# Delta-rule block inverse on one Trainium2 core: level blocks packed into column tiles, products of the neighbouring chunks moved between the two products of a level

## Chip, core and metric

The kernel runs on one core of one Trainium2 chip, as one launch. The metric is the device time of the whole program in microseconds (us). TensorE (PE), VectorE (DVE), ScalarE (ACT) and GpSimd (POOL) each run their own instruction stream in order, and wait for each other through semaphores; SyncE (SP) issues the loads. All data is fp32; a plain fp32 product appears as two passes on TensorE.

## What is computed

A two-layer encoder over 16 meta tokens and 1024 tokens of width 1024: a gated DeltaNet mixer and a SwiGLU block, then stick-breaking attention and another SwiGLU block. Only the DeltaNet mixer's chunk loop is touched by the change. For each of 8 heads and each chunk:

```python
diff = G[..., :, None] - G[..., None, :]
decay = jnp.where(incl, jnp.exp(jnp.where(incl, diff, 0.0)), 0.0)
kk = jnp.einsum('bhnid,bhnjd->bhnij', k, k)
lower = jnp.eye(CHUNK) + jnp.where(strict, beta[..., :, None] * decay * kk, 0.0)
rhs = jnp.concatenate([beta[..., None] * v, (beta * jnp.exp(G))[..., None] * k], axis=-1)
sol = lax.linalg.triangular_solve(lower, rhs, left_side=True, lower=True, unit_diagonal=True)
...
def step(S, inp):
    u = u_b - w_c @ S
    o = qd @ S + a_c @ u
    S = S * jnp.exp(gl) + kd.T @ u
```

The kernel uses chunks of 104 tokens (ten of them, 1040 = 16 + 1024) and replaces the triangular solve by a product with the explicit inverse of `lower`.

## The kernel before

The program runs in phases: the input projection (32 column blocks), the chunk loop of the delta rule, the output projection, SwiGLU, the K/V and Q projections, attention, the output projection and SwiGLU. The chunk loop is a software pipeline written out by hand. An iteration `c` holds three chunks: the "head" `h = c + 1` (key norms, key products, decays, the first mask), the "levels" of chunk `c` (the inverse), and the "tail" `t = c - 1` (state, solve, outputs, gating). Each engine's function runs the same loop, `for c in range(-1, NC + 1)` and in it `for v in range(LEVELS - 1)`, six slots, and the order of the calls in it is the order of its instructions. The 8 heads are two groups `g` of `HG = 4`; a group's operands lie side by side, 4 x 104 = `GW` = 416 columns.

The inverse is made by doubling. `NT` (VectorE, `scores`) holds the negated strict part, transposed, and GpSimd's `mask(c, k, g)` cuts out of it, by the constant `lvl[:, k]`, the blocks that lie below the diagonal blocks of level k, into one of three slots of `LT`. `U` starts as the first mask plus the identity (`first_mask` on GpSimd, `first_u` on VectorE). At each level v from 0 to 5: `level_t` (L1815; L1791 for the first, `first_t`) transposes U on TensorE, ScalarE copies the result from PSUM to `T` (`copy_t`, L938); `level_x` (L1799) multiplies LT and T, ScalarE copies to `Xs` (`copy_x`, L933); `level_u` (L1808) multiplies Xs and U, and VectorE adds the result to U (`add_u`, L1359). Each of these is four full 104 x 104 products for a group, although most of a level's blocks are empty. Bank `2 * g` of PSUM (`PS`) takes the transposes and X, bank `2 * g + 1` takes the result of `level_u`.

On TensorE a slot runs: the products ahead of X (`from_state` L1827 in slot 0, `key_sums` L1732 in slot 1, `to_state` L1858 in slot 2, `key_products` L1768 in slot 3, `turned` L1782/L1784 in slots 4 and 5), then X of both groups, U of both groups, then a second set (`solved` L1835 in slot 0, `outputs` L1845 in slot 1, `key_sums` in slot 2, `output_sums` L1866 in slot 3, `key_products` in slot 4, `first_t` in slot 5), then T. This text calls both sets fillers. Some need results of ScalarE: the key sums of slot 2 write banks that `result` (ScalarE, L946 and L947: `osq` and `o`) must have read, the output sums of slot 3 a bank that the Ln of `norms` (L881, `rr`) reads, the key products of slot 4 banks that the Ln of `result_norm` (L954, `ro`) reads. On VectorE `residue` (L1367) stands behind `gated` (L1386, L1389) of the last result, and the solve needs it.

Of the kernel before, what the change touches and what calls it, by code (L numbers as in the profile page):

```python
# [30 lines left out]
LTB = 3  # L31
# [94 lines left out]
def trunk(nc, x, meta_tokens, gdn_norm_g, gdn_w_in, gdn_conv_w, gdn_a_log, gdn_dt_bias, gdn_onorm_g,  # L126
# [17 lines left out]
    with ctx:  # L144
# [125 lines left out]
        with ExitStack() as a:  # L270
# [14 lines left out]
            LT = pair("LT", [C, LTB, GW])  # L285
# [7 lines left out]
            T = pair("T", [C, GW])  # L293
            Xs = pair("Xs", [C, GW])
# [43 lines left out]
        for n in ("ss kk tr x xu ut ks up op sp oss rn eg dec vt xc tc oc orn dm kn nt att u1 u kd r us snew on "  # L338
                  "sq m0 lt qk sm2").split():
            cs[n] = [sem(f"c_{n}{g}") for g in range(2)]  # L340
# [3 lines left out]
        def by_head(t):  # L344

            return t.rearrange("p (h j) -> p h j", h=HG)

# [237 lines left out]
        def _(pool):  # L585
# [69 lines left out]
            for g in range(2):  # L655
                pool.memset(S[g][:, :], 0.0).then_inc(c_s0, 1)

            def mask(c, k, g):
# [3 lines left out]
                if k > 3:  # L662
                    pool.wait_ge(cs["x"][g], 6 * c + k - 3)
                elif c:
                    pool.wait_ge(cs["x"][g], 6 * c + k - 3)
                pool.tensor_tensor(by_head(LT[g][:, (k - 1) % LTB, :]), by_head(NT[c % 2][g][:, :]),  # L666
                                   lvl[:, k, :].unsqueeze(1).broadcast_to([C, HG, C]), ALU.mult).then_inc(cs["lt"][g], 1)
# [18 lines left out]
            def fade(t, g):  # L686
# [5 lines left out]
                else:  # L692
                    pool.wait_ge(c_s0, 2)
# [128 lines left out]
        def _(act):  # L822
# [107 lines left out]
            def copy_x(c, v, g):  # L930

                act.wait_ge(cs["x"][g], 6 * c + v + 1)
                act.activation(Xs[g][:, :], PS[0:C, 2 * g, 0:GW], ACT.Copy).then_inc(cs["xc"][g], 1)  # L933

            def copy_t(c, v, g):

                act.wait_ge(cs["ut"][g], 6 * c + v + 2)
                act.activation(T[g][:, :], PS[0:C, 2 * g, 0:GW], ACT.Copy).then_inc(cs["tc"][g], 1)  # L938

# [28 lines left out]
            for c in range(-1, NC + 1):  # L968
                levels, t, h = 0 <= c < NC, c - 1, c + 1
                tail, head = 0 <= t, h < NC  # L970
                for v in range(LEVELS - 1):
                    if levels:
                        copy_x(c, v, 0)
                        copy_x(c, v, 1)
                    if v == 0 and head:
# [28 lines left out]
                    if v == 5 and head:  # L1004
                        values(h, 1)
                        copy_t(h, -1, 0)
                        copy_t(h, -1, 1)
                    if levels and v < LEVELS - 2:
                        copy_t(c, v, 0)
                        copy_t(c, v, 1)  # L1010
# [179 lines left out]
        def _(dve):  # L1190
# [117 lines left out]
            dve.wait_ge(mm_chunk, P_GO.mm0)  # L1308

# [39 lines left out]
            def first_u(h, g):  # L1349

                dve.wait_ge(cs["m0"][g], h + 1)
                u3 = by_head(U[h % 2][g][:, :])
# [835 lines left out]
```

## Time and profile before

| | |
|---|---|
| time, median of 3 runs | 3194.19 us (3193.92 to 3195.01) |
| time of the profiled execution | 3194.15 us |
| its span | 3192.5 us |
| PE busy | 3072.3 us (96%) |
| DVE, ACT, POOL busy | 1606.5, 885.2, 687.9 us |
| granted TensorE clock, mean | 0.992 |
| chunk loop, first X to the last chunk's U | about 446 to 863 us |

The span is the time between the first and the last instruction of the profiled execution; 1.65 us of its time lie outside. PE busy is the time in which a product was under way, not the time at its peak; the clock is the share of 2.4 GHz that TensorE was granted, with 0.50 for 1.2 GHz.

### The profile page before, as it was taken

Reading aid. Unit: us, or ns where it says so; the run is one execution under the profiler, and the core shown is the slowest. Engines: PE = TensorE matmul, PEld = TensorE weight load, DVE = VectorE, ACT = ScalarE, POOL = GpSimd, SP = SyncE. Lnnn points to the kernel's source line nnn. Section 1 sums busy time; section 2 is a strip of 40 time slices with the busy share of each in tenths; the row PEclk is TensorE's granted clock in tenths of the full one; section 3 lists DMA queues with packets and bytes.
Section 4 is the critical chain, followed back from the end, with each engine's and each line's share of the span. In section 5 each row is a group of like instructions: output and inputs, shape, how many; then the busy total and the mean of one; then the engine's idle time right before and its main releaser. Section 6 shows DMA issues by size and latency. Waiting matters only on the chain.

```text
span 3192.5 us, 47692 instructions
## 1 busy us (share of the span) xinstructions
PE 3072.3 (96%) x19504; PEld 2804.0 (88%) x19504; DVE 1606.5 (50%) x2016; ACT 885.2 (28%) x1546; POOL 687.9 (22%) x565
## 2 busy tenths in 40 slices
PE   7999989999999999999998999999999999999998
PEld 6999979998899999999998998777788777777776
DVE  5777446676543443334445333499954343333343
ACT  3211235555422111111112101377732111111112
POOL 3000136665311000100001101366611000000000
PEclk9999999999999999999999999999999999999999
DMA  2333311111111111111111224233211111111111
GB/s 89 94 94 94 115 48 54 55 55 49 38 40 60 39 53 45 41 45 46 46 39 34 80 94 126 76 83 70 61 34 60 46 39 53 46 46 46 46 39 66
DMA packets 196953, 190.37 MB, mean 60 GB/s; under 512 B 7595, under 2 KB 171580, under 8 KB 196812
## 3 DMA queue, kind: packets, MB, share of 16 engines
q1 hardware_dynamic: 188748, 158.60, 17.2%
q0 software_dynamic: 8064, 29.76, 2.8%
q8 instruction: 104, 1.70, 0.2%
q14 instruction: 37, 0.30, 0.0%
HBM read 154.35 MB, written 33.98 MB: 59 GB/s over the span
## 4 chain that ended last, share of the span: by engine, by line
PE 89%; DVE 6%; ACT 2%; issue 1%; DMA 1%; POOL 0%; SPq 0%; ACTq 0%; DVEq 0%; POOLq 0%
PE PS L1662 19%; PE PS L1664 19%; PE PS L1663 19%; PE PS L1980 5%; PE PS L1978 5%; PE PS L1979 5%; PE PS L1799 3%; DVE PB L1592 2%; PE PS L1808 2%; DVE PS L1592 2%; PE PS L2062 1%; PE PS L1815 1%; PE PS L2078 1%; PE PS L1768 1%; PE PS L2029 1%
## 5 line engine op out<-in xcount | busy, mean ns | idle before, releaser
L1662 PE MATMUL PS<-YH,WL 128*128 128x348 f32 (+1 forms) x3040 | 1040.8, 342 | 14.8 <-DVE hT L1527 14.1
L1663 PE MATMUL PS<-YL,WH 128*128 128x348 f32 (+1 forms) x3040 | 1038.2, 342 | 0.0
L1664 PE MATMUL PS<-YH,WH 128*128 128x348 f32 (+1 forms) x3040 | 1037.4, 341 | 0.0
L1662 PEld LDWEIGHTS PS<-YH,WL 128*128 128x128 f32 x3040 | 571.5, 188 | 61.1 <-DVE hT L1527 19.0
L1663 PEld LDWEIGHTS PS<-YL,WH 128*128 128x128 f32 x3040 | 571.3, 188 | 37.4 <-issue 1.0
L1664 PEld LDWEIGHTS PS<-YH,WH 128*128 128x128 f32 x3040 | 572.3, 188 | 35.6
L749 POOL TENSOR_TENSOR gact<-gact,rs 128x346 f32<-128x346 f32 (+2 forms) x110 | 118.7, 1080 | 1326.5 <-ACT gact L1046 1326.5
L1527 DVE TENSOR_TENSOR hT<-PS,hT 128x346 f32<-128x346 f32 (+2 forms) x440 | 252.0, 586 | 188.2 <-PE PS L1980 188.2
L1978 PE MATMUL PS<-AH,WL 128*128 128x346 f32 (+2 forms) x880 | 309.9, 352 | 12.8 <-DVE AL L1517 6.4
L1980 PE MATMUL PS<-AH,WH 128*128 128x346 f32 (+2 forms) x880 | 310.1, 352 | 0.0
L1979 PE MATMUL PS<-AL,WH 128*128 128x346 f32 (+2 forms) x880 | 309.9, 352 | 0.0
L1052 ACT ACTIVATE AH<-aact 128x1040 fp32r<-128x1040 f32 (+1 forms) x44 | 46.9, 1067 | 864.2 <-DVE aact L1514 864.2
L1514 DVE TENSOR_TENSOR aact<-PS,gact 128x346 f32<-128x346 f32 (+2 forms) x110 | 64.7, 588 | 419.4 <-PE PS L1664 419.4
L1194 DVE TENSOR_TENSOR WL<-raw,WH 128x1024 fp32r<-128x1024 f32 x204 | 250.2, 1244 | 46.4 <-ACT WH L826 44.9
L1978 PEld LDWEIGHTS PS<-AH,WL 128*128 128x128 f32 x880 | 166.3, 189 | 29.1 <-issue 7.1
L1980 PEld LDWEIGHTS PS<-AH,WH 128*128 128x128 f32 x880 | 166.5, 189 | 15.6
L1979 PEld LDWEIGHTS PS<-AL,WH 128*128 128x128 f32 x880 | 166.4, 189 | 15.6
L1504 DVE TENSOR_TENSOR gact<-PS,rs 128x346 f32<-128x346 f32 (+2 forms) x110 | 64.6, 587 | 223.8 <-PE PS L1664 223.7
L1592 DVE TENSOR_TENSOR_SCAN PB<-PB 128x1040 f32<-128x1040 f32 (+3 forms) x64 | 158.1, 2470 | 20.4 <-ACT PB L1115 20.4
L826 ACT ACTIVATE WH<-raw 128x1024 fp32r<-128x1024 f32 x148 | 150.8, 1047 | 35.1 <-DMA raw<-in_ffn_w_gate_up 32.4
L1046 ACT ACTIVATE gact<-gact 128x346 f32<-128x346 f32 (+2 forms) x110 | 60.4, 549 | 321.8 <-DVE gact L1504 321.6
L666 POOL TENSOR_TENSOR LT<-NT,lvl 104x416 f32<-104x416 f32 x120 | 132.1, 1126 | 0.0
(265 smaller groups left out, 4239.8 us busy)
## 6 DMA issues: line engine op xcount, KB each, us to landing
raw<-in_ffn_w_gate_up SPq DMA_DIRECT2D x88, 512.0 KB, 3.7
raw<-in_ffn_w_down SPq DMA_DIRECT2D x44, 512.0 KB, 3.7
s_in<-obuf POOLq DMA_DIRECT2D x32, 520.0 KB, 4.4
raw<-in_gdn_w_in SPq DMA_DIRECT2D x32, 512.0 KB, 4.1
Xqk<-s_in SPq DMA_DIRECT2D x10, 832.0 KB, 4.4
s_kv<-obuf POOLq DMA_DIRECT2D x16, 520.0 KB, 4.1
raw<-in_w_kv SPq DMA_DIRECT2D x16, 512.0 KB, 3.9
qraw<-s_q SPq DMA_DIRECT2D x32, 256.0 KB, 6.9
```

Of the source, the lines that this page charges most:

```text
L666: pool.tensor_tensor(by_head(LT[g][:, (k - 1) % LTB, :]), by_head(NT[c % 2][g][:, :]), lvl[:, k, :].unsqueeze(1).broadcast_to([C, HG, C]), ...
L749: pool.tensor_tensor(gact[:, o], gact[:, o], rs[:, t0:t0 + n], ALU.mult).then_inc(gate_2, 1)
L826: act.activation(WH[s][:, :], raw[s][:, :], ACT.Copy).then_inc(w_hi, 1)
L1194: dve.tensor_tensor(WL[s][:, :], raw[s][:, :], WH[s][:, :].bitcast(F32), ALU.subtract).then_inc(w_lo, 1)
L1527: dve.tensor_tensor(dst, PS[:, banks[u % len(banks)], 0:n], dst, ALU.add).then_inc(d_add, 1)
L1592: dve.tensor_tensor_scan(P, P, P, 1.0, ALU.mult, ALU.bypass).then_inc(t_p, 1)
L1662: pe.matmul(PS[:, bank, 0:n], wl, xh, start=(k == 0), stop=False)
L1663: pe.matmul(PS[:, bank, 0:n], wh, xl, start=False, stop=False)
L1664: m = pe.matmul(PS[:, bank, 0:n], wh, xh, start=False, stop=(k == KT - 1))
L1978: pe.matmul(bank, wl, ah, start=(t == 0), stop=False)
L1979: pe.matmul(bank, wh, al, start=False, stop=False)
L1980: y = pe.matmul(bank, wh, ah, start=False, stop=(t == 1))
```

## The change

Six of the inverse's steps are rewritten; the fillers keep their code and change place.

- `M` takes the place of `U` through the levels 0 to 4: it is U transposed, so the matrix is kept the other way round. The first transpose moves ahead of the addition of the identity: `first_t` transposes the first mask, and `first_m` (VectorE, two operations a group, behind `add_u` of slot 5) adds the identity from PSUM, into the packed blocks `MB` and into `M`. `first_u` and the per-level transposes with their copies (`level_t`, `copy_t`) are gone.
- The rows of a level that matter are packed: `BELOW` and `WIDTH` say which blocks, 48 to 64 columns for a head in place of 104. Two heads then fit beside each other as two column tiles (`tile_position=(0, 64 * h)`).
- `level_x` at levels 0 to 3 makes "turns", products of the packed blocks with the identity (4 for a group, 52 or 48 stationary columns, 104 moving), and then X (4 products with 64 stationary columns, 52 or 48 moving), both into bank `2 * g`; ScalarE copies turns and X at once to `TX` (128 x 464). At level 4 the turns are 8 products on tiles of 32 columns. At level 5 there are four transposes and four products on one tile.
- `level_u` at levels 0 to 4 is two products for a group, each with two heads stacked on the 128 rows of `TX`; `add_u` adds the result to the rows of M that change, and for v < 3 first to the half of the next level's packed blocks (`MB`) that just changed. The other half is copied by ScalarE (`later_half`), right behind the copies of X. Level 5 ends in `U` again, for which ScalarE copies `X5` in two pieces and U.
- The masks of GpSimd are packed in the same way, and each level has its own place in `LT`, so a mask waits only for the X of the chunk before.
- Order on TensorE: U of a slot stands behind the second set of fillers.
- At the loop's start GpSimd clears `LT` and part of `X5`, VectorE clears two banks of `PS`.

TensorE in slot 2 of a full chunk, before: to_state, X (`T,LT`), U (`U,Xs`), the key sums, T:

```order
L1858 MATMUL PS<-Ru,Kd_1 128x128 x3
L1799 MATMUL PS<-T,LT 104x104 [waits c_lt0,c_tc0]
L1799 MATMUL PS<-T,LT 104x104 x3
L1799 MATMUL PS<-T,LT 104x104 [waits c_lt1,c_tc1]
L1799 MATMUL PS<-T,LT 104x104 x3
L1808 MATMUL PS<-U_0,Xs 104x104 [waits c_xc0]
L1808 MATMUL PS<-U_0,Xs 104x104 x3
L1808 MATMUL PS<-U_1,Xs 104x104 [waits c_xc1]
L1808 MATMUL PS<-U_1,Xs 104x104 x3
L1732 MATMUL PS<-sq,ones 128x416 [waits c_oc1,c_oc0,c_sq1]
L1733 MATMUL PS<-sq,ones 128x416
L1815 MATMUL PS<-ident,U_0 104x104 [waits c_u0]
```

The same slot now (`ident,MB` are turns, `M,LT` X, `TX` U):

```order
L1944 MATMUL PS<-Ru,Kd_1 128x128 x3
L1866 MATMUL PS<-ident,MB 48x104 [waits c_ml0,c_mh0]
L1866 MATMUL PS<-ident,MB 48x104 x3
L1876 MATMUL PS<-M,LT 64x48 [waits c_lt0,c_u0]
L1876 MATMUL PS<-M,LT 64x48 x3
L1866 MATMUL PS<-ident,MB 48x104 [waits c_ml1,c_mh1]
L1866 MATMUL PS<-ident,MB 48x104 x3
L1876 MATMUL PS<-M,LT 64x48 [waits c_lt1,c_u1]
L1876 MATMUL PS<-M,LT 64x48 x3
L1789 MATMUL PS<-sq,ones 128x416 [waits c_oc1,c_oc0,c_sq1]
L1790 MATMUL PS<-sq,ones 128x416
L1896 MATMUL PS<-TX 104x96 [waits c_xc0]
```

The key sums, which wait for `c_oc0` and `c_oc1`, stood behind U and now stand between X and U; slots 3 and 4 move in the same way.

ScalarE in the same slot, before: the copies of X, then the result of the tail chunk, then the copies of T:

```order
L933 ACTIVATE Xs_0<-PS 104x416 [waits c_x0]
L933 ACTIVATE Xs_1<-PS 104x416 [waits c_x1]
L946 ACTIVATE osq_0<-PS 128x416 [waits c_on0,c_oss0,c_op0]
L947 ACTIVATE o_0<-PS 128x416
L946 ACTIVATE osq_1<-PS 128x416 [waits c_on1,c_oss1,c_op1]
L947 ACTIVATE o_1<-PS 128x416
L938 ACTIVATE T_0<-PS 104x416 [waits c_ut0]
```

and now:

```order
L968 ACTIVATE TX_0<-PS 128x464 [waits c_x0]
L968 ACTIVATE TX_1<-PS 128x464 [waits c_x1]
L980 ACTIVATE MB_0<-M_0 104x4x3x8
L980 ACTIVATE MB_1<-M_1 104x4x3x8
L988 ACTIVATE osq_0<-PS 128x416 [waits c_on0,c_oss0,c_op0]
L989 ACTIVATE o_0<-PS 128x416
L988 ACTIVATE osq_1<-PS 128x416 [waits c_on1,c_oss1,c_op1]
L989 ACTIVATE o_1<-PS 128x416
```

The two copies into `MB` come in between, and the copies of T are gone.

VectorE from the end of slot 5 into slot 0, before:

```order
L1346 TENSOR_TENSOR Kd1_1<-PS,kdx_1 104x512 [waits c_sp1,c_dec1,c_tr1]
L1353 TENSOR_TENSOR U1_1<-U1_1,ident 104x416 [waits c_m01]
L1359 TENSOR_TENSOR U0_0<-PS,U0_0 104x416 [waits c_xu0]
L1359 TENSOR_TENSOR U0_1<-PS,U0_1 104x416 [waits c_xu1]
L1386 TENSOR_TENSOR o_0<-o_0,ro_0 128x416 [waits c_oc0,c_orn0]
L1389 SCALAR_TENSOR_TENSOR onx<-o_0,pvec,Gt 128x4x104 [waits c_gate,c_on0]
L1367 TENSOR_TENSOR Ru_0<-V0_0,PS 104x512 [waits c_sp0,c_vt0,c_ks0]
```

and now:

```order
L1388 TENSOR_TENSOR Kd1_1<-PS,kdx_1 104x512 [waits c_sp1,c_dec1,c_tr1]
L1415 TENSOR_TENSOR U0_0<-PS,U0_0 64x4x40 [waits c_xu0]
L1415 TENSOR_TENSOR U0_1<-PS,U0_1 64x4x40 [waits c_xu1]
L1395 TENSOR_TENSOR MB_0<-PS,ident 104x4x52 [waits c_ft0]
L1397 TENSOR_TENSOR M_0<-PS,ident 104x416
L1395 TENSOR_TENSOR MB_1<-PS,ident 104x4x52 [waits c_ft1]
L1397 TENSOR_TENSOR M_1<-PS,ident 104x416
L1442 TENSOR_TENSOR o_0<-o_0,ro_0 128x416 [waits c_oc0,c_orn0]
L1445 SCALAR_TENSOR_TENSOR onx<-o_0,pvec,Gt 128x4x104 [waits c_gate,c_on0]
L1423 TENSOR_TENSOR Ru_0<-V0_0,PS 104x512 [waits c_sp0,c_vt0,c_ks0]
```

Four operations that wait for the first transposes (`c_ft`) now stand ahead of the gating and the residue; one of `first_u` went.

The diff, cut to its core (the calls that follow from it and the semaphore counts are left out):

```diff
+BELOW = [(2, 4, 26, 2), (4, 8, 13, 4), (8, 16, 6, 8), (16, 32, 3, 16), (32, 40, 2, 32)]
+WIDTH = [52, 52, 48, 48, 64]
+TXW = 2 * C + 256
...
+        def lower(t, v):
...
+        def upper(t, v):
...
+        def split(t, v):
...
             def mask(c, k, g):
...
-                pool.tensor_tensor(by_head(LT[g][:, (k - 1) % LTB, :]), by_head(NT[c % 2][g][:, :]),
-                                   lvl[:, k, :].unsqueeze(1).broadcast_to([C, HG, C]), ALU.mult).then_inc(cs["lt"][g], 1)
+                if c:
+                    pool.wait_ge(cs["x"][g], 6 * (c - 1) + k)
...
+                    pool.tensor_tensor(split(lt, v), lower(n3, v),
+                                       lower(lvl[:, k, :], v).unsqueeze(1).broadcast_to([C, HG, count, width]),
+                                       ALU.mult).then_inc(cs["lt"][g], 1)
...
             def copy_x(c, v, g):
                 act.wait_ge(cs["x"][g], 6 * c + v + 1)
-                act.activation(Xs[g][:, :], PS[0:C, 2 * g, 0:GW], ACT.Copy).then_inc(cs["xc"][g], 1)
-
-            def copy_t(c, v, g):
...
+                if v < 5:
+                    act.activation(TX[g][:, :], PS[:, 2 * g, 0:TXW], ACT.Copy).then_inc(cs["xc"][g], 1)
...
+            def later_half(v, g):
+                b = 2 << v
+                src, dst = lower(by_head(M[g][:, :]), v), split(by_head(MB[g][:, :])[:, :, 0:WIDTH[v]], v)
+                act.activation(dst[:, :, :, b // 2:b], src[:, :, :, b // 2:b], ACT.Copy).then_inc(cs["ml"][g], 1)
...
                         copy_x(c, v, 0)
                         copy_x(c, v, 1)
+                    if levels and v < 3:
+                        later_half(v + 1, 0)
+                        later_half(v + 1, 1)
...
             dve.wait_ge(mm_chunk, P_GO.mm0)
+            for g in range(2):
+                dve.memset(PS[:, 2 * g, :], 0.0)
...
+            def first_m(h, g):
+                dve.wait_ge(cs["ft"][g], h + 1)
...
             def add_u(c, v, g):
                 dve.wait_ge(cs["xu"][g], 6 * c + v + 1)
-                u2 = U[c % 2][g][:, :]
-                dve.tensor_tensor(u2, PS[0:C, 2 * g + 1, 0:GW], u2, ALU.add).then_inc(cs["u"][g], 1)
...
+                        dve.tensor_tensor(new, y[:, :, 1:2 * n:2, :], old, ALU.add).then_inc(cs["mh"][g], 1)
+                        dve.wait_ge(cs["mh"][g], 4 * c + v + 2)
+                    dve.tensor_tensor(dst, y, dst, ALU.add).then_inc(cs["u"][g], 1)
...
             def level_x(c, v, g):
-                pe.wait_ge(cs["tc"][g], 6 * c + v + 1)
-                pe.wait_ge(cs["lt"][g], 6 * c + v + 1)
-                for i in range(HG):
-                    m = pe.matmul(PS[0:C, 2 * g, i * C:(i + 1) * C], hd(LT[g][:, v % LTB, :], i), hd(T[g], i), start=True, stop=True)
...
+                            pe.matmul(PS[64 * h:64 * h + n, 2 * g, q * C:(q + 1) * C], MB[g][:, 64 * i:64 * i + n], ident[0:C, 0:C],
+                                      start=True, stop=True, tile_position=(0, 64 * h))
...
+                        for r, c0 in ((0, 32), (32, 72)):
+                            pe.matmul(PS[64 * h + r:64 * h + r + 32, 2 * g, q * C:(q + 1) * C], M[g][:, i * C + c0:i * C + c0 + 32],
+                                      ident[0:C, 0:C], start=True, stop=True, tile_position=(0, 64 * h + r))
+                    pe.wait_ge(cs["u"][g], 7 * c + v + 1)
+                    pe.wait_ge(cs["lt"][g], 6 * c + v + 1)
...
+                        m = pe.matmul(split(PS[64 * h:64 * h + 64, 2 * g, c0:c0 + n], v), LT[g][:, 256 * v + 64 * i:256 * v + 64 * i + 64],
+                                      upper(hd(M[g], i), v), start=True, stop=True, tile_position=(0, 64 * h))
...
             def level_u(c, v, g):
...
+                    for q in range(2):
+                        x3 = TX[g][:, 2 * C + 128 * q:2 * C + 128 * q + 128].rearrange("p (h a) -> p h a", h=2)[:, :, 0:n]
+                        m = pe.matmul(PS[0:C, 2 * g + 1, 2 * n * q:2 * n * q + 2 * n].rearrange("p (h a) -> p h a", h=2),
+                                      TX[g][:, q * C:(q + 1) * C], x3, start=True, stop=True)
...
                     if levels:
                         level_x(c, v, 0)
                         level_x(c, v, 1)
-                        level_u(c, v, 0)
-                        level_u(c, v, 1)
...
                         key_products(h, 1)
+                    if levels:
+                        level_u(c, v, 0)
+                        level_u(c, v, 1)
```

## Rows read from the trace of the kernel before

**Rows 1.** A window of the chunk loop: length, busy time by engine, clock.

```profile
700.00:750.00 50.00, 48.57 (x435) 45.04 (x434) 35.93 (x59) 25.32 (x55) 33.30 (x28) 1.00 0.14 44
```

**Rows 2.** Timeline of TensorE, one chunk: start, length, engine, line, operation, passes [idle before].

```profile
698.05 1.91 PE L1827 MATMUL PS<-S,Kde 128*104 128x128 f32 x16
699.80 1.63 PE L1799 MATMUL PS<-T,LT 104*104 104x104 f32 x16
701.30 1.71 PE L1808 MATMUL PS<-U,Xs 104*104 104x104 f32 x16
702.85 1.91 PE L1835 MATMUL PS<-Ru,U 104*104 104x128 f32 x16
704.60 0.88 PE L1815 MATMUL PS<-ident,U 104*104 104x104 f32 x8
705.31 0.88 PE L1732 MATMUL PS<-sq,ones 128*128 128x416 f32 x2
...
717.38 1.71 PE L1808 MATMUL PS<-U,Xs 104*104 104x104 f32 x16
719.83 0.94 PE L1732 MATMUL PS<-sq,ones 128*128 128x416 f32 x2 [0.74 <-ACT o L947]
...
724.92 1.71 PE L1808 MATMUL PS<-U,Xs 104*104 104x104 f32 x16
726.59 1.64 PE L1866 MATMUL PS<-osq,ones 128*128 128x416 f32 x4
...
731.16 1.71 PE L1808 MATMUL PS<-U,Xs 104*104 104x104 f32 x16
733.56 1.62 PE L1768 MATMUL PS<-KQ 128*104 128x208 f32 x8 [0.69 <-ACT ro L954]
...
740.38 1.91 PE L1827 MATMUL PS<-S,Kde 128*104 128x128 f32 x16
```

**Rows 3.** Timeline of ScalarE in slot 2: the last copy of X, the last of the result.

```profile
717.54 0.52 ACT L933 ACTIVATE Xs<-PS 104x416 f32<-104x416 f32 x1 [0.22 <-PE PS L1799]
...
719.14 0.54 ACT L947 ACTIVATE o<-PS 128x416 f32<-128x416 f32 x1
```

**Rows 4.** VectorE: a group by line (busy, mean ns), two lines' ns min/median/max, the residue.

```profile
L1359 DVE TENSOR_TENSOR U<-PS,U 104x416 f32<-104x416 f32 x61 | 34.9, 586 | 22.5 <-PE PS L1808 20.2
L1386 DVE TENSOR_TENSOR o<-o,ro x20: 576/932/1492, 529.2 to 885.5; 128x416 f32<-128x416 f32 x20
L1389 DVE SCALAR_TENSOR_TENSOR onx<-o,pvec,Gt x20: 651/1344/1844, 530.7 to 886.2; 128x416 f32<-128x416 f32 x20
743.62 1.27 DVE L1367 TENSOR_TENSOR Ru<-V,PS 104x512 f32<-104x512 f32 x2
```

**Rows 5.** Timeline of TensorE in attention: products on two column tiles (L2078, L2081).

```profile
2085.55 0.23 PE L2031 MATMUL PS<-maskb,identb 128*128 128x128 bf16 x1
2085.71 1.97 PE L2078 MATMUL PS<-PTb,dV 128*64 128x128 f32 x32
2087.51 0.26 PE L2081 MATMUL PS<-PTb,dV 128*64 128x32 f32 x4
2087.69 0.66 PE L2062 MATMUL PS<-ident,PB 128*128 128x128 f32 x4
```

**Rows 6.** Windows after and around idle stretches of TensorE; columns as in Rows 1.

```profile
464.00:466.00 2.00, 2.00 (x13) 2.00 (x13) 0.00 (x0) 0.78 (x2) 0.00 (x0) 0.50 0.00 0
860.00:862.00 2.00, 2.00 (x13) 2.00 (x13) 0.00 (x0) 1.39 (x3) 0.00 (x0) 0.50 0.00 0
1710.00:1720.00 10.00, 6.85 (x44) 6.59 (x43) 3.94 (x5) 2.35 (x2) 0.00 (x0) 1.00 0.19 52
```

**Rows 7.** Timeline of TensorE: long waits in the first and the last chunk.

```profile
460.25 1.43 PE L1815 MATMUL PS<-ident,U 104*104 104x104 f32 x8 [3.58 <-DVE U L1359]
...
858.74 2.10 PE L1799 MATMUL PS<-T,LT 104*104 104x104 f32 x16 [2.22 <-ACT T L938]
...
863.37 1.91 PE L1827 MATMUL PS<-S,Kde 128*104 128x128 f32 x16
```

More of the change, by code:

```diff
@@ L284, in trunk @@
             Kd[0] = pair("Kd0", [C, 512])
-            LT = pair("LT", [C, LTB, GW])
+            LT = pair("LT", [C, 5 * 256 + 160])
             NT[1] = pair("NT1", [C, GW])
@@ L292, in trunk @@
             Kd[1] = pair("Kd1", [C, 512])
-            T = pair("T", [C, GW])
-            Xs = pair("Xs", [C, GW])
+            M = pair("M", [C, GW])
+            TX = pair("TX", [128, TXW])
+            X5 = pair("X5", [C, 256])
+            MB = pair("MB", [C, 256])
             Ru = pair("Ru", [C, 512])
@@ L337, in trunk @@
         cs = {}
-        for n in ("ss kk tr x xu ut ks up op sp oss rn eg dec vt xc tc oc orn dm kn nt att u1 u kd r us snew on "
+        for n in ("ss kk tr x xu ft ks up op sp oss rn eg dec vt xc mh ml oc orn dm kn nt att u kd r us snew on "
                   "sq m0 lt qk sm2").split():
@@ L346, in by_head @@
             return t.rearrange("p (h j) -> p h j", h=HG)
+        def lower(t, v):
+            first, step, count, width = BELOW[v]
+            lead = max(0, first + width - step)
+            return t[..., lead:lead + step * count].rearrange(("p (m w) -> p m w" if len(t.shape) == 2 else "p h (m w) -> p h m w"),
+                                                              w=step)[..., first - lead:first - lead + width]
+        def upper(t, v):
+            b, count = 2 << v, BELOW[v][2]
+            if v == 4:
+                return t[..., 0:96].rearrange(("p (m w) -> p m w" if len(t.shape) == 2 else "p h (m w) -> p h m w"), w=32)[..., 0:3:2, :]
+            return t[..., 0:2 * b * count].rearrange(("p (m w) -> p m w" if len(t.shape) == 2 else "p h (m w) -> p h m w"),
+                                                     w=2 * b)[..., 0:b]
+        def split(t, v):
+            return t.rearrange(("p (m w) -> p m w" if len(t.shape) == 2 else "p h (m w) -> p h m w"), w=BELOW[v][3])
         t_load = [sem("t_load0"), sem("t_load1")]
@@ L1005, in _ @@
                         values(h, 1)
[L1006 to L1010, printed above, removed]
             high(2, 0)
@@ L1308, in _ @@
             dve.wait_ge(mm_chunk, P_GO.mm0)
+            for g in range(2):
+                dve.memset(PS[:, 2 * g, :], 0.0)
             def differences(h, g):
@@ L1414, in _ @@
                         keys(h, 1)
-                        first_u(h, 1)
                     if levels:
@@ L1418, in _ @@
                         add_u(c, v, 1)
+                    if v == 5 and head:
+                        first_m(h, 0)
+                        first_m(h, 1)
                     if v == 0 and tail:
@@ L1440, in _ @@
                     if v == 4 and head:
-                        first_u(h, 0)
                         scores(h, 1)
@@ L1804, in level_u @@
                 pe.wait_ge(cs["xc"][g], 6 * c + v + 1)
[L1805 to L1816 removed]
+                if v < 5:
+                    n = WIDTH[v]
+                    for q in range(2):
+                        x3 = TX[g][:, 2 * C + 128 * q:2 * C + 128 * q + 128].rearrange("p (h a) -> p h a", h=2)[:, :, 0:n]
+                        m = pe.matmul(PS[0:C, 2 * g + 1, 2 * n * q:2 * n * q + 2 * n].rearrange("p (h a) -> p h a", h=2),
+                                      TX[g][:, q * C:(q + 1) * C], x3, start=True, stop=True)
+                else:
+                    for i in range(HG):
+                        m = pe.matmul(PS[0:64, 2 * g, 40 * i:40 * i + 40], X5[g][:, 64 * i:64 * i + 64],
+                                      U[c % 2][g][:, i * C + 64:(i + 1) * C], start=True, stop=True)
+                m.then_inc(cs["xu"][g], 1)
             def from_state(t, g):
@@ L1920, in _ @@
                         first_t(h, 1)
-                    if levels and v < LEVELS - 2:
-                        level_t(c, v, 0)
-                        level_t(c, v, 1)
             def residual(ph, nxt):
```

91 lines of the change are left out of this document (64 added, 27 removed).

## Prediction

> **What bounds the kernel now.** I read the windows first: in the chunk loop (about 446 to 863 us) TensorE is busy 48.6 of 50 us at a granted clock of 1.00, VectorE 36, GpSimd 33, ScalarE 25 [rows 1]. So TensorE bounds this stage, and the rest of the program is not touched. Then the timeline of one chunk [rows 2]: from one state product (L1827, 698.05) to the next (740.38) is 42.33 us, and eight of the ten chunks run this way. A chunk is six slots, one for each level v = 0 to 5. Slot 0 shows the blocks: X of both groups 699.80 to 701.30 (1.50, 16 passes of 94 ns), U 1.55, then the filler (L1835), then T 0.71 (704.60 to 705.31): 3.76 us of inverse in a slot. The only TensorE waits of note stand in front of two fillers: the key sums at 719.83 [0.74 idle, for ScalarE's o] and the key products at 733.56 [0.69, for ro]. The fillers thus depend on ScalarE work that stands behind the copies of X; U lies in between and covers most of that wait. This is what I follow below.
>
> **What TensorE no longer does.** Column tiles first. In the attention stage 32 passes of 128 columns with 64 stationary columns on two tiles take 1.80 us, 56 ns a pass [rows 5]; the state product's 16 passes of the same 128 columns take 1.75 us, 109 ns each [rows 2]. So two tiles run together, at 0.51 of the price. The new turns of levels 0 to 3 (8 passes of 104 columns for a group) then cost 8 x 94 x 0.51 = 0.38 us, X (8 passes of 48 to 52 columns) lies between 24 ns a pass (columns alone) and 56; the four passes of 32 columns take 0.18 us, 45 ns [rows 5], the nearest row, so 0.36. U is 4 passes of 104 columns: 0.39. Entering tiles costs about 0.1 us: the bf16 product at 2085.55 is followed after 0.16 us. For both groups: turns and X 2 x 0.74 + 0.1 = 1.57, U 0.78 (0.74 at 96 columns), 2.35 in place of 3.76.
> Changing the tiling mode "drains the TensorE" in the words of the Trainium skill (TensorEngine Tiling (Array Packing), Key Properties). No such gap shows at 2085.55 to 2085.71; were each of some 14 switches a chunk to wait out that product's 0.23 us, it would add about 2 us a chunk, 16 in all, and the sum below would be 3221.
> Level 4 turns 16 passes for a group on tiles of 32 columns. Both passes of an fp32 product go to the same tile, and starts are in order, so I let two tiles overlap, not four: 16 x 48 = 0.75 us. With X and four entries, 2 x (0.75 + 0.35) + 0.3 = 2.5 us; U at 128 columns 0.86.
> The same page (Theoretical Speedup) gives up to 4x at 32 columns; by it the turn would be 0.38, and the sum 6 us lower, 3199.
> Level 5: transposes 0.36 and X 8 passes on one tile, 60 ns, 0.48, for each group.
>
> **What takes the cover away.** The fillers now stand between X and U [the order of TensorE above]. E is X's end. ScalarE starts the last copy 0.16 after E (717.38, 717.54) and does its 416-column activations every 0.40 us (717.54 to 719.14 for four) [rows 3].
> Slot 2: the key sums need o of both groups. Before, they began 2.45 after X ended (719.83 - 717.38), with U's 1.55 in between. Now the two copies MB<-M stand ahead of the results as well: a quarter of the columns, between 0 and 0.40 us each, 0.17 by the columns and a small fixed part. The wait is 2.45 + 0.37 = 2.82 us, and all of it is idle, since U is behind.
> Slot 3: the output sums need the Ln of the key norms: 726.59 - 724.92 = 1.67, now 1.69 idle.
> Slot 4: the key products need the Ln of the result: 733.56 - 731.16 = 2.40, now 2.42 idle.
> Slot 0: the solve (L1835) needs the residue, and VectorE reaches it after first_m and the gating of the last result. First_m adds two operations for each group that must follow the first transposes, where first_u ran before them. Counted from the transposes' end: group 1's pair is done at 1.43 (each group 0.3 + 0.5, from 0.586 for 416 columns [rows 4], the second pair behind the first); gating G; residue 0.65 (two in 1.27) and 0.05 to start: 2.13 + G. TensorE is there after the state product 1.75 and 1.57, at 3.32. G is 0.58 + 0.65 at the least, 0.93 + 1.34 = 2.27 at the medians, 2.8 in the chunk shown [rows 4]: these operations stretch beside GpSimd. GpSimd still runs the same row of products there, with shorter masks, so I take the median: wait 1.1 (0.1 to 1.7).
> Slot 1: the outputs need the updates, which come at most 3 us after U of slot 0, about when TensorE gets there: no wait.
> At nothing: VectorE's two steps of add_u in levels 0 to 2 (a quarter and half of the columns of 0.586 us, one semaphore between) lie under the filler ahead of the next X; if VectorE were late, the turns would wait for c_mh. GpSimd's masks have half the columns or less and run up to a chunk ahead; if they were slower than now, X would wait for c_lt. No DMA and no queue of SP is moved.
> Level 5 has no filler between X and U. ScalarE copies three pieces for each group (416 columns and two of 128), about 0.9 us by the 0.40; TensorE waits some 0.3 and 0.5. With 0.84 and 0.1 for X, twice, and 0.45 for U, twice: 3.6 us from X to U's end, where X and U took 3.05.
>
> **The sum for a chunk**, after minus before (slot before: 3.76, plus the wait of rows 2):
> Slot 0: 1.57 + 0.78 + 1.1 - 3.76 = -0.3. Slot 1: 2.35 - 3.76 = -1.4. Slot 2: 1.57 + 2.82 + 0.74 - 3.76 - 0.90 = +0.5. Slot 3: 1.57 + 1.69 + 0.74 - 3.76 - 0.12 = +0.1. Slot 4: 2.5 + 2.42 + 0.86 - 3.76 - 0.85 = +1.2. Slot 5: 3.6 - 3.05 = +0.55. Together +0.65, eight chunks: +5 (-3 to +12).
> The ends: in the first chunk no result exists, so slots 0, 1 and 3 have no filler that waits. There U waits only for the copy: 0.16, some 0.55 and a start, then U, ends about 1.15 us after E; a level is some 2.7 us, against 3.76 and a copy of T that nothing covered. The 3.58 us wait of 460.25 for VectorE behind the decay differences [rows 7] stays but begins earlier; first_u goes from the path to the first X. I take -8 (-4 to -12), net of GpSimd's and VectorE's new memsets. The last chunk has no head: -2 (0 to -4); its 2.22 us wait for ScalarE [rows 7] stays. Ends: -10.
>
> **The clock.** Idle time of TensorE has a second price. After the idle of 3.58 us before 460.25 the clock stood at 0.50 (1.2 GHz) at 464 to 466, after 2.22 us before 858.74 at 860 to 862; an idle of 3.15 us in 1710 to 1720 left it at 1.00 (2.4 GHz) [rows 6, 7]. So idles of this size cost the clock in two cases of three. X and U after it show the price: 4.63 us from 858.74 to 863.37 against 3.05, so 1.6 us. The new idles of 2.82 and 2.42 us, twice a chunk for eight chunks, are of this size: 16 x 0.6 x 1.7 = +16 us (0 to 32). The idles of 1.7 and 1.1 I leave at nothing: none under 2.2 is followed by 0.50 in these rows.
>
> **Forecast:** 3194.15 (this execution, span 3192.5; median 3194.19, the same) + 5 - 10 + 16 = 3205 us.
>
> **Rivals.**
> *The clock holds.* Idles of 2.4 and 2.8 us sit between stretches of 5 us full of work, as at 1710 to 1720, where it held. Then 3194 + 5 - 10 = 3189 (3178 to 3197). It decides at the granted clock of slots 3 and 5. Against it: 858.74. Chance 0.22.
> *The waits are hidden, and TensorE's saved work all counts* (faster; the change does what it says): 5 x 1.41 less 0.9 for level 4's turns leave 6 to 7 us a chunk, with 5 more at the ends about -70: 3124. It needs ScalarE to have o, Ln and ro ready when X ends. The order of ScalarE speaks against it: they are queued behind the copies that wait for X. Chance 0.04.
> *The clock falls twice a chunk and stays down longer* (slower still): the fall at 460 lasted past 466, over twice the price: 16 x 2.5 = 40, 3229 (3216 to 3243). Chance 0.18.
> The forecast: 0.56.
>
> **How the numbers follow.** Same means 3187.8 to 3200.6 (0.2%, 6.4 us, is what a measurement can tell from no change). Faster: the second rival and 0.09 of the first, 0.13. Same: the other 0.13 of the first and 0.09 of the forecast, whose lower bounds reach there, 0.22. Slower 0.65. The range 3183 to 3230 leaves out the second rival, a little of the first below, some of the third above, about 0.2; its width is mostly the clock's.
>
> **What would show it.** In the new trace: idle in front of the key sums of slot 2 (about 2.8 us, for ScalarE's o), of the key products of slot 4 (2.4, for ro), of the output sums (1.7, for rr) and of the solve (1.1, for VectorE's residue); in windows of 2 us the clock at 0.50 behind the first two; turns and X of a group 0.74 us; TensorE busy less, near 80% of the stage, VectorE and GpSimd less too. It is wrong if the fillers begin within 0.5 us of X's end, if the clock stays at 1.00 in all chunks, or if tiles run one after the other (X block 2.9 us, +1.3 a slot).

## The result and the profile after

The changed kernel takes 3212.22 us (median of 5 runs, 3212.11 to 3218.34) where the kernel before took 3194.47 beside it. The ratio is 1.0059 with a 95% interval of 1.0044 to 1.0074: slower by 0.6%, 18 us. The forecast was 3205 us, in a range of 3183 to 3230, with slower as the likeliest outcome. The profiled execution is the slowest of the five, 3218.34 us with a span of 3216.7; the ledgers below are made against it. The other four are 5 to 6 us shorter, at a mean clock of 0.981 and 0.982 against 0.979.

The first view is the windows of the chunk loop (length, busy time of TensorE, weight loads, VectorE, ScalarE and GpSimd, granted clock, DMA). It is to be read beside [rows 1].

```profile
650.00:700.00 50.00, 40.38 (x438) 33.79 (x438) 27.26 (x62) 19.55 (x45) 20.99 (x23) 0.90 0.15 44
700.00:750.00 50.00, 38.53 (x396) 32.35 (x396) 25.34 (x58) 20.94 (x49) 20.48 (x23) 0.90 0.18 56
```

TensorE was busy 48.57 of 50 us at a clock of 1.00 before. Now it is busy about 39.5, at 0.90, and no other engine has come near its limit: all of them are less busy than before. So the time went into waiting and into a slower clock, not into work. The waits of TensorE from 440 to 890 us say for whom (line waited at, releaser: us in total, times, longest).

```profile
PE PS L1789 <- ACT o L989: 21.8, 8, 2.7
PE PS L1825 <- ACT ro L996: 18.6, 8, 2.3
PE PS L1921 <- DVE Ru L1423: 12.9, 8, 1.9
PE PS L1952 <- ACT rr L915: 12.7, 8, 1.6
PE PS L1900 <- ACT U L974: 6.1, 10, 2.4
PE PS L1944 <- ACT rr L915: 4.5, 7, 0.7
```

L1789 is the key sums of slot 2, L1825 the key products of slot 4, L1921 the solve of slot 0, L1952 the output sums of slot 3, L1900 the U product of level 5 (slot 5) and L1944 the state update, which stands ahead of X in slot 2. Before, the first two waits were 0.74 and 0.69 us a chunk [rows 2]; now they are 2.7 and 2.3. The timeline of TensorE through slots 2 to 4 of one chunk (start, length, engine, line, operation, passes, [idle before]) shows the shape; it is to be read beside [rows 2]:

```profile
682.29 0.53 PE L1866 MATMUL PS<-ident,MB 104*48 104x104 f32 x8
682.65 0.39 PE L1876 MATMUL PS<-M,LT 104*64 104x48 f32 x8
685.76 1.73 PE L1789 MATMUL PS<-sq,ones 128*128 128x416 f32 x2 [2.72 <-ACT o L989]
687.28 1.59 PE L1790 MATMUL PS<-sq,ones 128*128 128x416 f32 x2
688.67 1.58 PE L1896 MATMUL PS<-TX 128*104 128x96 f32 x8
690.04 2.44 PE L1825 MATMUL PS<-KQ 128*104 128x208 f32 x8
692.42 0.56 PE L1866 MATMUL PS<-ident,MB 104*48 104x104 f32 x8
...
695.37 1.64 PE L1952 MATMUL PS<-osq,ones 128*128 128x416 f32 x4 [1.59 <-ACT rr L915]
...
702.68 2.98 PE L1825 MATMUL PS<-KQ 128*104 128x208 f32 x8 [2.33 <-ACT ro L996]
705.50 1.04 PE L1896 MATMUL PS<-TX 128*104 128x128 f32 x8
```

Turns (L1866) and X (L1876) are short now, 0.36 to 0.40 and 0.22 to 0.32 us a group from start to start. The fillers that follow are not ready. And behind two of them the same products take nearly twice their time: the key sums 1.52 from start to start (685.76, 687.28) against 0.77 in the kernel before (719.83 to 720.60). The windows of 2 us show why; the clock stands at 0.50, its lower level (1.2 GHz):

```profile
680.00:682.00 2.00, 2.00 (x24) 1.88 (x24) 1.45 (x2) 0.52 (x1) 2.00 (x3) 1.00 0.35 95
686.00:688.00 2.00, 2.00 (x4) 0.93 (x5) 0.00 (x0) 0.00 (x0) 0.00 (x0) 0.50 0.00 0
688.00:690.00 2.00, 2.00 (x10) 1.60 (x9) 0.37 (x2) 0.00 (x0) 0.00 (x0) 0.50 0.00 0
702.00:704.00 2.00, 1.32 (x4) 1.20 (x5) 0.00 (x0) 1.57 (x4) 0.00 (x0) 0.51 0.45 186
```

ScalarE in slot 2 of the next chunk shows what TensorE waits for; it is to be read beside [rows 3]:

```profile
730.30 1.13 ACT L968 ACTIVATE TX<-PS 128x464 f32<-128x464 f32 x2 [2.00 <-PE PS L1876]
731.33 0.45 ACT L980 ACTIVATE MB<-M 104x96 f32<-104x96 f32 x2
731.67 0.51 ACT L988 ACTIVATE osq<-PS 128x416 f32<-128x416 f32 x1
732.07 0.52 ACT L989 ACTIVATE o<-PS 128x416 f32<-128x416 f32 x1
732.47 0.53 ACT L988 ACTIVATE osq<-PS 128x416 f32<-128x416 f32 x1
732.87 0.54 ACT L989 ACTIVATE o<-PS 128x416 f32<-128x416 f32 x1
```

ScalarE is idle for 2.00 us, waiting for X, while the result that its next four activations read is long there; they stand behind the copies of X in its program. The key sums need the last of them.

**The ledger.** From one state product to the next (L1913) most full chunks take 47.8 us in place of 42.33 [rows 2] (the first of the eight 45.1, one 49.2), and the eight chunks between the first and the last take 855.17 - 473.99 = 381.18 us in place of 338.67: +42.5. The first chunk ends at 473.99 in place of 486.38 (-12.4); the last takes 30.4 in place of 38.3 (-8.0). What follows the loop is 2.1 us longer. Together +24.2, the difference of the two profiled spans.

### The profile page after: what moved, and what is told of

Read it like the earlier page. It is cut to its first block, busy times and chain, and to the rows that moved or that the text cites. A ratio compares the mean times of both kernels' runs of the same rounds, so it can differ in the third digit from the quotient of the medians.

```text
span 3216.7 us, 48279 instructions
## 1 busy us (share of the span) xinstructions
PE 3038.8 (94%) x19744; PEld 2742.2 (85%) x19744; DVE 1567.8 (49%) x2098; ACT 852.8 (27%) x1526; POOL 635.2 (20%) x569
## 4 chain that ended last, share of the span: by engine, by line
PE 85%; DVE 8%; ACT 3%; issue 2%; DMA 1%; POOL 0%; SPq 0%; DVEq 0%; ACTq 0%; POOLq 0%
PE PS L1719 19%; PE PS L1721 19%; PE PS L1720 19%; PE PS L2064 5%; PE PS L2062 5%; PE PS L2063 5%; DVE PB L1649 2%; DVE PS L1649 2%; PE PS L2146 1%; PE PS L1825 1%; PE PS L1896 1%; PE PS L2162 1%; PE PS L1921 1%; DVE dec L1359 1%; PE PS L2113 1%
## 5 line engine op out<-in xcount | busy, mean ns | idle before, releaser
L860 ACT ACTIVATE WH<-raw 128x1024 fp32r<-128x1024 f32 x148 | 150.8, 1047 | 32.2 <-DMA raw<-in_ffn_w_gate_up 29.5
L865 ACT ACTIVATE WH<-raw 128x1024 fp32r<-128x1024 f32 x56 | 59.4, 1060 | 265.8 <-DVE raw L1239 265.7
```

Source lines behind the costliest of these rows:

```text
L860: act.activation(WH[s][:, :], raw[s][:, :], ACT.Copy).then_inc(w_hi, 1)
```

## The experiments

The theory after the result: TensorE's work of a chunk fell by about 7 us, as meant. U, which used to lie between X and the filler, covered the time in which ScalarE and VectorE make the filler's operands; behind the change it no longer does, and the saved work comes back as waits. The idle time then lowers the clock, which is a second loss. The rival: TensorE's own work did not shrink as thought (tiles that run one after the other, gaps at changes of the tiling), and the waits only fill what is left.

**U in front of the filler (e1).** The only edit: U of both groups directly behind X on TensorE, as before the change.

```diff
+                        level_u(c, v, 0)
+                        level_u(c, v, 1)
...
-                    if levels:
-                        level_u(c, v, 0)
-                        level_u(c, v, 1)
```

> The changed kernel with one thing put back: U of a slot stands directly behind X on TensorE, the second fillers behind U. Order theory (the fillers wait for ScalarE work that stands behind the copies of X, and the idle time lowers the clock): U now lies inside those waits. Idle in front of the key sums about 2.72 - 0.75 - 0.4 = 1.6 us, of the output sums about 0.5, of the key products about 1.1; no idle above 2 us, clock 1.00 in nearly all of the loop; a chunk 47.8 - 4.9 (time at half clock) - 3 x 0.75 - 0.75 (U inside the solve's wait) + 0.4 (slot 1, a bare copy) = 40.3 us; the program about 3152. Tile theory (the small products themselves hold the clock down, whatever the order): the clock stays near 0.88 in the loop and the time above 3190.

Measured: 3162.77 us (3157.05 to 3165.12), 0.9899 of before (0.9882 to 0.9915). The waits of TensorE, same view as above:

```profile
PE PS L1789 <- ACT o L989: 11.6, 8, 1.5
PE PS L1825 <- ACT ro L996: 7.9, 8, 1.0
PE PS L1921 <- DVE Ru L1423: 4.1, 7, 0.6
PE PS L1952 <- ACT rr L915: 2.6, 8, 0.3
```

A chunk takes 39.81 us, and the clock falls in one chunk of the eight (41.38). The tiles are the same as in the changed kernel, so the rival falls: it is the place of U that made the packing a loss. The chunk took less than the 40.3 us expected, although U, right behind X, has to wait for the copies, so that its eight passes take 1.19 us at 104 columns in place of 0.90. The 11 us by which 3152 was missed lie elsewhere. The gain was read in an execution of the changed kernel 6 us above the median that it was taken from; and of this kernel the profiled execution is the fastest (3157.05), the other three stand 5 to 8 us above it, at a mean clock of 0.990 against 0.992.

**ScalarE's order (e2).** The changed kernel, with ScalarE's work for the fillers ahead of the copies of X, which wait for TensorE.

```diff
                 for v in range(LEVELS - 1):
+                    if v == 2 and tail:
+                        result(t, 0)
+                        result(t, 1)
+                    if v == 3 and head and h:
+                        norms(h, 1)
+                    if v == 4 and tail:
+                        result_norm(t, 0)
+                        result_norm(t, 1)
                     if levels:
                         copy_x(c, v, 0)
                         copy_x(c, v, 1)
```

(the same calls go from behind the copies.)

> The changed kernel with ScalarE's order turned: the result (slot 2), the second key norms (slot 3) and the result norm (slot 4) stand ahead of the copies of X of their slot; TensorE's order stays as changed. Order theory: their inputs are ready a filler earlier, so the three waits in front of the key sums, output sums and key products (2.72, 1.59, 2.33 us) fall below 0.4 each, the clock holds at 1.00, the solve's wait of 1.9 stays; a chunk 47.8 - 4.9 - 6.6 + 0.5 = 36.8 us, the program about 3212 - 8 x 11 = 3124, faster than both kernels. Rival: ScalarE is simply too late in these slots, and the copies of X move to where U waits for them: waits of the same size in front of U, a gain under 2 us a chunk, 3195 or more.

Measured: 3129.52 us (3129.29 to 3131.71), 0.9795 of before (0.9778 to 0.9811). The waits for o, ro and, in slot 3, rr are gone; what is left:

```profile
PE PS L1921 <- DVE Ru L1423: 13.7, 8, 1.9
PE PS L1944 <- ACT rr L915: 4.7, 7, 0.7
PE PS L1900 <- ACT U L974: 4.1, 10, 0.4
```

A chunk takes 36.71 us. The first of the eight takes 33.85, since no result is gated before it and so the solve does not wait (nor does the state update), and three take 38.35 to 38.37: the clock did not hold at 1.00 as expected, but fell in these three behind the solve's wait. This gives TensorE's work of a chunk in the packed form: 36.71 - 1.90 - 0.66 - 0.41 = 33.74 us, where it was 42.33 - 0.74 - 0.69 = 40.90 [rows 2]. The packing takes about 7 us of work out of each chunk. These differences are good to some tenths only: the idle shown is counted from the modelled end of the product ahead, and from start to start a wait costs up to 0.16 us more (0.90 for the 0.74 in front of the key sums before).

**The same order without the packing (e6).** The control for the last: the kernel before, with the same edit on ScalarE.

> The kernel before with only ScalarE's order of e2_act_first. If the order is worth something because the packed levels left TensorE too little work to cover ScalarE's queue, it is worth here no more than the two waits that the kernel before had, 0.74 and 0.69 us a chunk: 8 x 1.43 = 11 us, 3183 us. If the order were worth by itself what it gave behind the packing (83 us from 3212 to 3129), the packing would have nothing to do with the gain, and this would stand near 3112 us.

Measured: 3185.42 us (3184.49 to 3185.94), 0.9969 of before (0.9957 to 0.9982). A chunk goes from 42.33 to 41.39; a new wait of 0.88 us in slot 4, in front of U for the copy of X, gives back part of what the two waits cost. So ScalarE's order is worth 9 to 10 us without the packing and 83 behind it. With this order on both sides the packing is worth 3185 - 3130 = 56 us.

**Passes in place of idle time (e3).** The changed kernel with dummy products of 48 columns, written to columns that nobody reads, between X and the filler: 12 in slot 2, 10 in slot 4 (an fp32 product is two passes, so 24 and 20 rows).

```diff
+                    if v in (2, 4) and levels and tail and head:
+                        for i in range(12 if v == 2 else 10):
+                            pe.matmul(PS[0:C, 1, 464:512], ident[0:C, 0:C], ident[0:C, 0:48], start=True, stop=True)
```

> The changed kernel with 12 products of the identity (48 columns) in slot 2 and 10 in slot 4 added on TensorE between X and the key sums and key products, in the eight full chunks; nobody reads them, the waits stay. If the clock is part of the price as read from the trace (about 10 us of each chunk at 0.50, 4.9 us lost), the clock stays at 1.00 behind the two waits and a chunk takes about 43 us: 3212 - 39 = 3173. If the idle time alone is the price: no change, 3212, or a little slower.

Measured: 3190.41 us (3187.82 to 3192.13), 0.9983 of before (0.9973 to 0.9992), 22 us less than the changed kernel though it does more. Its timeline shows that the fillers begin no earlier after X: the dummies and the wait that is left add up to 2.8 and 2.4 us, and from the start of the second X the key sums begin after 3.11 us (667.05 to 670.16), as in the changed kernel (682.65 to 685.76).

```profile
667.37 2.40 PE L1995 MATMUL PS<-ident 104*104 104x48 f32 x24
670.16 0.94 PE L1789 MATMUL PS<-sq,ones 128*128 128x416 f32 x2 [0.39 <-ACT o L989]
```

Three chunks in which the clock stays at 1.00 take 43.47 us, the first of the eight 40.61 (without the waits of the solve and of the state update), the other four 45.14. So a chunk of the changed kernel with all its waits, but at full clock, is about 43.47 us; the sum of e2's work and the six waits, 33.74 + 9.62 = 43.36, says nearly the same. The other 4.3 us of 47.8 are the clock's. The 3173 us expected were missed by 17. About 7 of them are the clock, which still fell in four chunks of the eight, as the dummies took the place of two waits of six; about 4 are the chunk of 43.47 in place of 43; and the gain had been read in an execution 6 us above the median that it was taken from.

**The halves behind the result (e4).** A smaller step of order: only the copies of the later half (L980) go behind the result in slot 2.

```diff
-                    if levels and v < 3:
+                    if levels and v < 2:
...
+                    if levels and v == 2:
+                        later_half(v + 1, 0)
+                        later_half(v + 1, 1)
```

> The changed kernel with the two copies into MB of slot 2 (later_half) behind the result on ScalarE. They are the part of slot 2's wait that the change itself puts on ScalarE. Order theory: the wait in front of the key sums falls from 2.72 to about 2.38 us, no more, since the copies of X are what the result stands behind; the program 3 us less by that, with the clock's falls about as many: 3205 to 3212. Rival (the added copies are the cause): the wait falls below 1 us and the time below 3190.

Measured: 3202.93 us (3192.4 to 3206.8 over 10 runs), 1.0017 of before (1.0006 to 1.0028); the wait of slot 2 fell from 2.72 to 2.38, by the 0.34 that the two copies take. The gain of 9 us is over three times 8 x 0.34 and the runs spread over 14 us: most of it is the clock, which fell less often: over the eight chunks its mean is 0.93 (474.33 to 839.68), in the changed kernel 0.89 (473.99 to 855.17). So the program came out below the 3205 to 3212 expected, though the wait did as the order theory says. Two chunks of this kernel took 42.67 us; the one from 797.01 to 839.68 kept it at 1.00 throughout, with waits of 1.42, 0.67, 2.38, 1.59, 2.33 and 0.41; the other chunks took 45.9 to 47.7. 42.67 less the waits is 33.87 of work, within 0.13 of e2; with the changed kernel's waits, 33.87 + 9.62 = 43.49, it gives the full-clock chunk of e3 again.

**The wait of the solve (e5).** ScalarE's order as above, and on VectorE the gating of the result of group 0 behind the residue of the next iteration.

```diff
                     if v == 0 and tail:
                         residue(t, 0)
                         residue(t, 1)
+                        if t:
+                            gated(t - 1, 0)
```

(in slot 5 this call is left only for the last chunk.)

> The changed kernel with two changes of order: ScalarE's (the result, its norms and the second group's query norms ahead of the copies of X, as in e2_act_first) and VectorE's (the gating of the result of group 0 goes behind the residue of the next iteration). Theory: the solve's wait of 1.90 us a chunk is the gating (about 3.0 us) that stands ahead of the residue on VectorE. It goes, and with it the fall of the clock in every second chunk (1.64 us each): 8 x (1.90 + 0.82) = 22 us off e2_act_first's 3129.5, 3108 us, chunk 34.8 us. Rival: the gating only moves onto the sums of X that follow on VectorE, and the 1.9 us come back as a wait of the next turns: 3125 to 3130 us, chunk 36.7 us.

Measured: 3110.91 us (3109.06 to 3113.93), 0.9739 of before (0.9723 to 0.9755). The solve's wait is gone, all chunks but the first (33.85) take 34.73 to 34.74 us, and the clock stays at 1.00 through them.

```profile
PE PS L1945 <- ACT rr L915: 4.6, 7, 0.7
PE PS L1901 <- ACT U L974: 4.1, 10, 0.4
```

**The wait of the state update (e7).** The same, and ScalarE's key norms of group 0 in slot 1 ahead of the decay masks.

```diff
                     if v == 1 and head:
+                        if h:
+                            norms(h, 0)
                         masked(h, 0)
                         masked(h, 1)
-                        if h:
-                            norms(h, 0)
```

> e5_act_first_late_gate and, on ScalarE in slot 1, the query norms of group 0 ahead of the decay masks of that chunk. Theory: the state update's wait of 0.66 us a chunk is the logarithm of those norms, which has its banks and stands behind masks that wait for VectorE's differences. It goes: 8 x 0.66 = 5 us off e5, about 3103 us. Rival: the masks are then late for the next chunk's key products, or the wait has another releaser, and nothing is gained: 3108 us or more.

Measured: 3104.43 us (3103.13 to 3106.76), 0.9717 of before (0.9701 to 0.9733), the fastest version: 91 us under the kernel before (3195.61 beside it) and 108 under the changed one. A chunk takes 33.86 us, and of it only the 0.41 us of level 5 are waited:

```profile
650.00:700.00 50.00, 49.59 (x568) 42.72 (x567) 35.68 (x90) 30.14 (x67) 27.80 (x32) 1.00 0.21 61
```

## Why the prediction was right, and where its sizes were off

The outcome (slower, by little) and its mechanism were as predicted: U no longer covers ScalarE, the saved work comes back as waits at the places named, and the clock turns even into a loss. The 3205 us stand 7 below the median and 13 below the profiled run. But that closeness rests on errors of both signs, and is in part luck:

| Term | predicted, us | measured, us |
|---|---|---|
| full chunk at full clock, less 42.33 | +0.65 | +1.1 |
| the eight chunks, without clock | +5 | +6 |
| clock in the eight chunks | +16 | +36 |
| first chunk | -8 | -12.4 |
| last chunk | -2 | -8.0 |
| behind the loop | 0 | +2 |

The eight chunks without clock are seven of 43.47 and the first, 40.61, which lacks the waits of the solve and of the state update; the clock is the rest of the 42.5. So the clock cost what the third rival said (40, chance 0.18) and over twice what the forecast held. The total stayed near the forecast, and not near that rival's 3229, because the two ends gave 20 us where I had booked 10, and because the median execution is 6 us under the profiled one.

**What TensorE no longer does: right, a little too dear.** Two column tiles do run together. A turn (8 passes) took 0.36 to 0.40 us of the 0.38 predicted, U 0.72 of 0.74 (96 columns). X was put at 45 ns a pass by [rows 5]; it took 28 (0.22 a group), close to the lower bound of 24. A block of turns and X for both groups is 1.30 us in e2 (666.85 to 668.15) in place of 1.57. For level 4 I let two tiles overlap and set 0.75 us; the rows show 0.49:

```profile
698.53 0.56 PE L1870 MATMUL PS<-ident,M 104*32 104x104 f32 x16
699.02 0.45 PE L1876 MATMUL PS<-M,LT 104*64 104x64 f32 x8
```

That is 31 ns a pass against 94: a factor of 3.1. The page TensorEngine Tiling (Array Packing) of the Trainium skill, Theoretical Speedup, gives up to 4x for this width, which by estimate would be 0.38 us; the measurement lies nearer to it than to the overlap of two that I assumed. For the drain at a change of tiling that its Key Properties state, slot 1 of e2 gives the price, since nothing is waited for there:

```profile
666.06 0.86 PE L1790 MATMUL PS<-sq,ones 128*128 128x416 f32 x2
666.85 0.57 PE L1866 MATMUL PS<-ident,MB 104*52 104x104 f32 x8
667.25 0.39 PE L1876 MATMUL PS<-M,LT 104*64 104x52 f32 x8
667.47 0.53 PE L1866 MATMUL PS<-ident,MB 104*52 104x104 f32 x8
667.83 0.39 PE L1876 MATMUL PS<-M,LT 104*64 104x52 f32 x8
668.15 0.47 PE L1931 MATMUL PS<-Qd,S 128*128 128x104 f32 x2
668.45 0.39 PE L1932 MATMUL PS<-attn,Ru 104*128 104x104 f32 x2
668.68 0.39 PE L1931 MATMUL PS<-Qd,S 128*128 128x104 f32 x2
```

From start to start, the key sums ahead of the tiles take 0.79 where they took 0.70 in the kernel before (706.03 to 706.73); the first turn 0.40, the second 0.36; the first X 0.22, the second, behind which the tiles are left, 0.32; the first product behind 0.30, the next 0.23. From the first X to the second turn the tiles stay and nothing is added. So a block costs about 0.3 us for entering and leaving, half of it inside the 1.30. The four blocks of levels 0 to 3 come to 1.2 us a chunk, and levels 4 and 5 change the tiling too. The 2 us a chunk that I worked out from that rule are thus about the right size, and the trace agrees with it; a gap of idle does not show, as I said, because the price lies in the products around the change. (The sentence had the right figure by an unclear sum: 14 x 0.23 is 3.2, and 2 only less what the terms already held for entering.) With it a block is 1.46, still under the 1.57 booked.

**The waits on ScalarE: right.** Key sums 2.82 predicted, 2.72 measured; output sums 1.69 and 1.59; key products 2.42 and 2.33. They came from intervals of the trace before, counted from X's end, plus the new copies of the later half at 0.17 each. The runs e2 and e1 show the cause from two sides, e6 that it is the packing that makes the order dear.

**The solve: mis-sized.** Predicted 1.1 (0.1 to 1.7), measured 1.90. The step that failed is the choice of G, the gating, at the medians of [rows 4], 2.27 us. Those 20 instructions are of both groups; the residue stands behind group 0's pair, which took 1.49 + 1.34 = 2.84 us in each full chunk before that has it. VectorE in slot 0, with one product of GpSimd beside it, and the second operation again in e5:

```profile
713.23 0.58 DVE L1442 TENSOR_TENSOR o<-o,ro 128x416 f32<-128x416 f32 x1
713.84 2.43 DVE L1445 SCALAR_TENSOR_TENSOR onx<-o,pvec,Gt 128x416 f32<-128x416 f32 x1
714.25 1.58 POOL L666 TENSOR_TENSOR sq<-Xqk 128x832 f32<-128x832 f32 x1
716.20 1.27 DVE L1423 TENSOR_TENSOR Ru<-V,PS 104x512 f32<-104x512 f32 x2
...
650.28 0.87 DVE L1445 SCALAR_TENSOR_TENSOR onx<-o,pvec,Gt 128x416 f32<-128x416 f32 x1
```

G is 0.58 + 2.43 = 3.0, its second operation over the longest of [rows 4], 1.84; with it the prediction's formula gives 2.13 + 3.0 - 3.32 = 1.8. The same instruction took 0.65 beside an idle GpSimd (e5, 654.93), 0.87 beside GpSimd's masks alone (e5, 650.28), and here, with all of `sq` inside its time as well, 2.43, which is 0.87 + 1.58 less 0.02. So it is longer by about the time that `sq` runs beside it. The first operation, beside a mask, kept its 0.58. This is read from rows, and was not tested by moving GpSimd's work; that the gating is the cause of the wait is shown by e5.

**The state update: missed.** I said that the outputs of slot 1 would not wait, and they do not. But the state update behind them, at the head of slot 2, for which I had no term, waits 0.67 us for rr of group 0, whose logarithm reads the two banks that L1944 writes. I had followed the outputs' operands through VectorE and not those banks. The run e7 removes the wait.

**Level 5: a little too cheap.** It waits 0.41 us in place of 0.3 + 0.5, but its products are dearer: 3.80 us from the transposes to U's end (e2, 689.81 to 693.61) in place of 3.6. Level 4 errs the other way, 1.75 us for turns and X (e2, 684.82 to 686.57) in place of 2.5. Together with the four cheaper blocks this makes up for most of the solve and the state update, which is why the chunk at full clock came out near: 43.47 against 42.98.

**The clock: the mis-sized term.** Predicted 0.6 falls for each of two waits, at 1.7 us; measured, both waits lowered it in all eight chunks (as behind 685.76 and 702.68 above), and the first fall cost more. From the key sums' start to the end of the key products ahead of slot 3's X the changed kernel takes 692.42 - 685.76 = 6.66 us where e2 takes 680.34 - 676.60 = 3.74: 2.9. The products of slot 4 take 2.82 (702.68 to 705.50) in place of 1.49: 1.3. Together 4.25 a chunk, against 2.0. The price of one fall was taken from the one behind 858.74 [rows 7]; the other case, behind 460.25, in which the clock stayed low longer [rows 6], I kept only as a rival with 0.18. At the key sums that rival was right. Also wrong was that waits of 1.1 to 1.7 are free: in the changed kernel itself the solve's waits of 1.59, 1.63 and 1.69 us (to 523.92, 571.78 and 619.69) were followed by 0.50 as well, and in e2 its wait of 1.90 was in every second chunk, at 1.64 us (38.35 - 36.71).

**The ends: mis-sized the other way.** The last chunk has no head, so its key sums and key products are missing and with them the waits that eat the gain. Most of the saved work counts there: 8.0 us, where I had booked 2. About 1.6 of the 8.0 is a fall of the clock that the kernel before has inside its last chunk (behind 858.74) and the changed kernel for the most part behind the loop (from 882.93), where it accounts for the +2. In the first chunk I let the 3.58 us wait for VectorE stay; it is gone, and the longest wait there is 2.81 us for GpSimd's `sq` in front of the key sums (449.79), so the chunk ends 12.4 us earlier in place of 8.

The falsifiers named ahead: fillers within 0.5 us of X's end, a clock at 1.00 throughout, tiles one after the other. None occurred in the changed kernel; the first two are what the eight full chunks of e7 look like.

## What to carry to other kernels

Work that lies between a product and its consumer's partner can be cover as well as cost: before shortening or moving it, write down for each filler behind it which engine makes its operands, where that stands in that engine's program, and when it would be ready if it stood first. Here the same packing is a loss of 18 us with the old orders on ScalarE and VectorE, and a gain of 91 with three steps of ScalarE moved ahead of the copies that wait for TensorE, one gating moved behind the residue and one norm ahead of the masks. And a wait of two microseconds on a TensorE-bound path is to be priced at up to twice its length: here the two largest waits were 5.05 us a chunk, and the clock behind them cost another 4.3.

## What was not expected of the hardware

The length of a single idle stretch did not decide whether the clock falls. In e2 two chunks in a row have the same wait of 1.90 us ahead of the solve (662.77 and 699.48); behind the first the clock stays at 1.00, behind the second it is 0.50:

```profile
662.00:664.00 2.00, 1.23 (x11) 1.23 (x12) 1.32 (x3) 0.92 (x4) 2.00 (x3) 1.00 0.04 8
664.00:666.00 2.00, 2.00 (x18) 1.74 (x17) 0.80 (x3) 0.00 (x0) 0.65 (x1) 1.00 0.00 0
...
698.00:700.00 2.00, 0.52 (x2) 0.52 (x3) 2.00 (x3) 1.62 (x7) 2.00 (x4) 0.88 0.00 0
700.00:702.00 2.00, 2.00 (x12) 2.00 (x11) 0.03 (x1) 0.00 (x0) 1.35 (x1) 0.50 0.04 8
```

In e4 waits of 2.38 and 2.33 us left it at 1.00 through a whole chunk, and lowered it in others. In the dummy-product kernel it fell behind an idle of 0.39 us (713.62), with 1.90 and 0.67 us of idle earlier in that chunk. What decides it beyond the single wait stays open here.

And tiles of 32 columns overlap further than two at a time, 31 ns a pass of 104 columns against 94 on the whole array, though the two passes of one fp32 product go to the same tile.
